# Prelude of a two-layer adaLN transformer: modulation row finished by pairs of K-tiles, first gate products pair by pair, first FFN step's weighing moved to its end

**Profiler page.** One profiled execution on the slowest core, in us unless ns is written; L12 is line 12 of the kernel. 1 busy time (PEld: TensorE's weight loads), 2 busy tenths in 40 slices (PEclk: granted clock), 3 DMA queues, 4 the chain that ended last, 5 costly groups with the idle time before them and its releaser, 6 DMA issues.

```text
span 1208.9 us, 20283 instructions
## 1 busy us (share of the span) xinstructions
PE 1150.4 (95%) x7856; PEld 1057.9 (88%) x7856; DVE 872.1 (72%) x1302; ACT 530.8 (44%) x681; POOL 64.6 (5%) x79
## 2 busy tenths in 40 slices
PE   6899999999997899999989999999999987999998
PEld 6899999898886789999979999998989866999996
DVE  7788788878765777666777888787886377645445
ACT  2334433445556443443354334435456545334432
POOL 2011110100000000000001101110000000000000
PEclk9899999989998899999989999999999788999999
DMA  9799889934611657778747998895551053765561
GB/s 305 255 309 315 295 300 331 323 115 142 188 39 53 208 186 250 231 238 273 262 141 257 303 329 303 296 326 172 180 175 53 18 201 120 235 207 167 169 203 70
DMA packets 160368, 258.35 MB, mean 214 GB/s; under 512 B 8365, under 2 KB 127277, under 8 KB 160319
## 3 DMA queue, kind: packets, MB, share of 16 engines
q1 hardware_dynamic: 140739, 182.25, 45.8%
q0 software_dynamic: 19584, 75.50, 18.5%
HBM read 256.56 MB, written 1.05 MB: 213 GB/s over the span
## 4 chain that ended last, share of the span: by engine, by line
PE 82%; DVE 9%; ACT 5%; DVEq 2%; issue 1%; DMA 1%; ACTq 0%; POOL 0%; POOLq 0%
PE bank L1079 17%; PE bank L1080 17%; PE bank L1081 17%; PE bank L1137 8%; PE bank L1138 7%; PE bank L1141 7%; DVE wlo L733 2%; PE bank L1337 2%; PE bank L1097 1%; DVE acc L691 1%; PE bank L1256 1%; ACT whi L431 1%; DMA ada<-in_w_ada_dram 1%; ACT hhi L473 1%; PE bank L1106 1%
## 5 line engine op out<-in xcount | busy, mean ns | idle before, releaser
L431 ACT ACTIVATE whi<-raw 128x2048 fp32r<-128x2048 f32 (+1 forms) x174 | 321.7, 1850 | 38.8 <-DMA raw<-in_w_up_dram 12.7
L733 DVE TENSOR_TENSOR wlo<-raw,whi 128x2048 fp32r<-128x2048 f32 (+2 forms) x130 | 281.7, 2198 | 27.1 <-ACT whi L431 25.9
L1079 PE MATMUL bank<-hhi,whi 128*128 128x256 f32 (+1 forms) x1008 | 288.3, 286 | 0.0
L1080 PE MATMUL bank<-hlo,whi 128*128 128x256 f32 (+1 forms) x1008 | 286.3, 284 | 0.0
L1081 PE MATMUL bank<-hhi,wlo 128*128 128x256 f32 (+1 forms) x1008 | 286.1, 284 | 0.0
L1079 PEld LDWEIGHTS bank<-hhi,whi 128*128 128x128 f32 (+1 forms) x1008 | 193.5, 192 | 2.4 <-issue 2.0
L1080 PEld LDWEIGHTS bank<-hlo,whi 128*128 128x128 f32 (+1 forms) x1008 | 193.5, 192 | 0.5 <-issue 0.5
L1081 PEld LDWEIGHTS bank<-hhi,wlo 128*128 128x128 f32 (+1 forms) x1008 | 193.5, 192 | 0.0
L479 ACT ACTIVATE eb<-bank 128x512 f32<-128x512 f32 x44 | 26.3, 597 | 367.5 <-PE bank L1141 367.5
L1137 PE MATMUL bank<-hhi,whi 128*128 128x256 f32 x736 | 185.5, 289 | 0.0
L1138 PE MATMUL bank<-hhi,wlo 128*128 128x256 f32 x736 | 184.6, 288 | 0.0
(11 more groups left out here) (187 smaller groups left out, 1377.9 us busy)
## 6 DMA issues: line engine op xcount, KB each, us to landing
ada<-in_w_ada_dram POOLq DMA_DIRECT2D x68, 1024.0 KB, 5.9
raw<-in_w_gate_dram SPq DMA_DIRECT2D x44, 1024.0 KB, 5.7
raw<-in_w_up_dram SPq DMA_DIRECT2D x44, 1024.0 KB, 7.1
raw<-in_w_down_dram SPq DMA_DIRECT2D x44, 1024.0 KB, 6.5
raw<-in_w_in_dram SPq DMA_DIRECT2D x28, 1024.0 KB, 6.2
raw<-in_w_out_dram SPq DMA_DIRECT2D x8, 512.0 KB, 3.4
raw<-in_w_out_dram SPq DMA_DIRECT2D x4, 1024.0 KB, 5.0
LG<-in_b_ada_dram SPq DMA_DIRECT2D x6, 512.0 KB, 8.2
```

What stands on the lines that cost most here:

```text
L431: last = act.activation(dst, src, ACT.Copy)
L733: last = dve.tensor_tensor(dst, src, hi.bitcast(F32), ALU.subtract)
L1079: pe.matmul(ps, l_hi, r_hi, start=first, stop=False)
L1080: pe.matmul(ps, l_hi, r_lo, start=False, stop=False)
```

**Old kernel.**

| | before |
|---|---|
| time, median of 3 runs (lowest to highest) | 1218.68 us (1216.43 to 1225.04) |
| the profiled execution: time, span in the trace | 1210.57 us, 1208.9 us |
| busy share of the span: TensorE (PE), VectorE (DVE), ScalarE (ACT) | 95%, 72%, 44% |
| moved by DMA from 10 to 20, 20 to 30, 30 to 40, 40 to 50 us | 338, 341, 318, 186 GB/s |
| TensorE busy from 0 to 10, 40 to 50, 50 to 60, 60 to 70 us | 1.85, 5.54, 10.00, 10.00 us |
| granted TensorE clock in 40 to 50, 50 to 60, 60 to 70 us | 0.66, 0.83, 1.00 |
| median from issue to landing of a 1 MB chunk of `w_ada` | 5.9 us |
| VectorE idle ahead of the split at 264.84 us, in the first mixing stage | 6.13 us |

**Computes.**

```python
cond = jax.nn.silu(c)
for l in range(DEPTH):
    mod = jnp.einsum('bd,de->be', cond, w_ada[l]) + b_ada[l]
    sh1, sc1, g1, sh2, sc2, g2, sh3, sc3, g3 = [m[:, None, :] for m in jnp.split(mod, N_MOD, axis=-1)]
    h = modulate(rms_norm(x, norm_ffn1[l]), sh1, sc1)          # h * (1 + sc1) + sh1
    x = x + 0.5 * g1 * swiglu(h, w_gate1[l], w_up1[l], w_down1[l])
    h = modulate(rms_norm(x, norm_mix[l]), sh2, sc2)
    x = x + g2 * token_mixing(h, w_in[l], ...)
    h = modulate(rms_norm(x, norm_ffn2[l]), sh3, sc3)
    x = x + 0.5 * g3 * swiglu(h, w_gate2[l], w_up2[l], w_down2[l])
```

**Change tried.** The even-odd scheme of the prelude goes. Six chunks are dotted with the conditioning vector as the loaded operand and the chunk's 256 columns moving, so that the product is a row in PSUM; ScalarE copies the row and TensorE turns it into two columns (`turn_row`). Chunks 1 and 2 are still weighed by VectorE. Chunks are loaded in the order 0, 4, 1, 5, 2, 6, 3, 7, so that shift and scale of two K-tiles come together; VectorE modulates h two K-tiles at a time (`first_pair`), and the first gate products run in four groups of two K-tiles (`gate_pair`), behind all dot products in TensorE's order. The loads of the first gate and up pieces wait for chunks 1 and 3. The turned x goes from PSUM to `hTf` unscaled, by ScalarE. The first FFN step is taken out of the loops; its two `ada` chunks are weighed by VectorE at its end, behind the splits of the next gate and up pieces, and the loop's second step begins with its own weighing. The alibi tables move to the first mixing stage; mask scratch moves out of `xn`.

```diff
+        pre_ada = {0: ada[:, 0, :, :], 4: ada[:, 1, :, :], 1: pre_heads[0], 5: pre_heads[1],
+                   2: LGs..., 6: ada[:, 0, :, :], 3: ada[:, 1, :, :], 7: pre_heads[0]}
+        WEIGHED = (1, 2)
+        DOTTED = (0, 4, 5, 6, 3, 7)
 # SyncE
-            sp.wait_ge(ada_full[0], 16)
-            gate_up(0, 0, 0, v_gate, v_up)
+            sp.wait_ge(pre_full[1], 16)
+            fill(0, 0, chunk_cols(raw[0]), v_gate[:, 0:KT, 0:CW])
+            sp.wait_ge(pre_full[3], 16)
+            fill(1, 0, chunk_cols(raw[1]), v_up[:, 0:KT, 0:CW])
 # GpSimd
+            for m in (0, 4, 1, 5, 2, 6, 3, 7):
+                if m in (6, 3):
+                    pool.wait_ge(row_done, DOTTED.index(0 if m == 6 else 4) + 1)
+                if m == 7:
+                    pool.wait_ge(pre_used, 1)
+                pool.dma_start(pre_ada[m], v_ada[:, 0:KT, m * CW:(m + 1) * CW]).then_inc(pre_full[m], 16)
 # ScalarE
+            (squares and roots of x, copy_row(0), turned x to hTf)
+            copy_row(4)
+            copy_row(5)
+            first_high(0)
+            first_high(1)
+            copy_row(6)
+            first_high(2)
+            copy_row(3)
+            split_hi(0, 0)
+            copy_row(7)
+            first_high(3)
+            act.sem_inc(hhi_ready, TT)
+            split_hi(1, 0)
 # VectorE
+            def first_pair(p):
+                ks = slice(2 * p, 2 * p + 2)
+                dve.wait_ge(sums_done, p + 1)
+                dve.tensor_tensor(both(modAB[:, :])[:, :, ks], both(PRE_SUMS[p][:, 0:4]), biasL[:, 0:2, ks], ALU.add)
+                dve.scalar_tensor_tensor(modA[:, ks], modA[:, ks], 1.0, colL[:, ks, N_MOD], ALU.add, ALU.mult)
+                dve.wait_ge(raw_h, 2 * TT)
+                for k in (2 * p, 2 * p + 1):
+                    last = dve.tensor_scalar(hTf[:, k, :], hTf[:, k, :], modA[:, k:k + 1], modB[:, k:k + 1], ALU.mult, op1=ALU.add)
+                last.then_inc(first_h, 1)
+                dve.wait_ge(first_hi, p + 1)
+                dve.tensor_tensor(hlo[:, ks, :], hTf[:, ks, :], hhi[:, ks, :].bitcast(F32), ALU.subtract).then_inc(first_lo, 1)
...
+            weigh_chunk(1)
+            first_pair(0)
+            first_pair(1)
+            weigh_chunk(2)
+            first_pair(2)
+            split_lo(0, 0)
+            first_pair(3)
...
+                opening = l == 0 and which == 0
+                if opening:
+                    ffn_step(l, which, 0, True, turn(l, U_FFN[which] + 1), False)
+                    weigh_two(l, 0)
+                with dve.Fori(1 if opening else 0, MID if last_ada else NF - 1) as i:
...
+                    if l == 0 and n in (0, 1):
+                        alibi(n)
 # TensorE
             def dot_chunk(m):
-                for j in range(CT):
-                    for k in range(KT):
-                        last = pe.matmul(PS[3][:, m * CT + j:m * CT + j + 1], pre_ada[m][:, 0, k, j * P:(j + 1) * P], cT[:, k:k + 1],
-                                         start=k == 0, stop=k == KT - 1)
+                for k in range(KT):
+                    last = pe.matmul(PRE_ROWS[n % 2][0:1, 0:CW], cT[:, k:k + 1], pre_ada[m][:, k, :], start=k == 0, stop=k == KT - 1)
+                last.then_inc(row_done, 1)
+            dot_chunk(0)
+            turn_h(0, 0)
+            dot_chunk(4)
+            turn_row(0)
+            turn_row(4).then_inc(sums_done, 1)
+            dot_chunk(5)
+            sum_ada(1, [0], PRE_SUMS[1], 0, pre_acc[1])
+            turn_row(5).then_inc(sums_done, 1)
+            dot_chunk(6)
+            sum_ada(2, [0], PRE_SUMS[2], 0, pre_acc[2])
+            turn_row(6).then_inc(sums_done, 1)
+            dot_chunk(3)
+            dot_chunk(7)
+            turn_row(3)
+            turn_row(7).then_inc(sums_done, 1)
+            for p in range(4):
+                last = gate_pair(p)
+            last.then_inc(g_done, 1)
```

More of the change, by code:

```diff
@@ L71, in build @@
     assert MID == 3 and KT * N_MOD == ADA_L * CT
-    ADA_PRE = 1
+    ADA_PRE = 0
     ADA_TURNS = (NF + 2 + NF, NF + 1)
@@ L150, in build @@
         GATE_BIAS = (0, 1, 0)
[L152 to L155, removed]
+        pre_heads = [heads[:, 8 * k:8 * k + 8, :] for k in range(2)]
+        pre_ada = {0: ada[:, 0, :, :], 4: ada[:, 1, :, :], 1: pre_heads[0], 5: pre_heads[1],
+                   2: LGs[:, :].rearrange("p (k n) -> p k n", k=KT), 6: ada[:, 0, :, :], 3: ada[:, 1, :, :], 7: pre_heads[0]}
+        WEIGHED = (1, 2)
+        DOTTED = (0, 4, 5, 6, 3, 7)
+        pre_acc = {1: acc[:, 0:1, :], 2: acc[:, 1:2, :]}
+        pre_row = lambda m: eb[0:1, 4 * S + DOTTED.index(m) % 2 * CW:4 * S + (DOTTED.index(m) % 2 + 1) * CW]
         rows = vs[0:N_MOD + 4, :, :]
@@ L164, in build @@
         e1 = eb[:, GRP * S:GRP * (S + P)].rearrange("p (h s) -> p h s", h=GRP)
[L165 to L170, removed]
+        pT_ = pT[:, :, :, :].rearrange("p a h t -> p (a h t)")
+        disti, dm4, dm16, strict_i, upper_i = (pT_[:, k * S:(k + 1) * S].bitcast(I32) for k in range(5))
+        upper_i = upper_i[:, 0:P]
+        distf, maskC, ge0, tmpf = selb[:, 0:S], sqr[:, 0, :], rqk[:, 0, :], rqk[:, 1, :]
         PS = [ctx.enter_context(nc.psum_tensor(f"bank{i}", [P, HALF], F32)) for i in range(8)]
@@ L174, in build @@
         GB, UB0, UB1, SB_ = PS[4], PS[5], PS[6], PS[7]
+        PRE_SUMS = (PS[3], PS[5], PS[6], PS[3])
+        PRE_ROWS = (PS[1], PS[2])
         PROJ = [PS[0], PS[1], PS[7]]
@@ L183, in build @@
         ada_full = [sem(f"ada_full{k}") for k in range(2)]
-        pre_full = [sem(f"pre_full{m}") for m in range(6)]
+        pre_full = {m: sem(f"pre_full{m}") for m in pre_ada}
+        pre_used = sem("pre_used")
+        row_done = sem("row_done")
+        row_read = sem("row_read")
+        raw_h = sem("raw_h")
+        sums_done = sem("sums_done")
+        first_h = sem("first_h")
+        first_hi = sem("first_hi")
+        first_lo = sem("first_lo")
+        gate_first = sem("gate_first")
         ada_used = [sem(f"ada_used{k}") for k in range(2)]
@@ L450, in boundary @@
                     act.preload_act_table(ACT.Silu)
-                if l == 0 and n == 0:
-                    split_hi(0, 0)
                 high_of_h(l, n)
-                if l == 0 and n == 0:
-                    split_hi(1, 0)
             def high_of_h(l, n):
@@ L473, in high_of_h, with ffn_step @@
                     act.activation(hhi[:, :, t * P:(t + 1) * P], hTf[:, :, t * P:(t + 1) * P], ACT.Copy).then_inc(hhi_ready, 1)
-            def ffn_step(l, which, i, ahead, after):
+            def ffn_step(l, which, i, ahead, after, gated=False):
                 base = turn(l, U_FFN[which])
@@ L478, in ffn_step @@
                 act.wait_ge(g_done, n + 1)
-                act.activation(silu, GB[:, :], ACT.Silu).then_inc(silu_ready, 1)
+                if gated:
+                    act.activation(silu[:, 0:S], GB[:, 0:S], ACT.Silu)
+                    act.activation(silu[:, S:2 * S], SB_[:, 0:S], ACT.Silu).then_inc(silu_ready, 1)
+                else:
+                    act.activation(silu, GB[:, :], ACT.Silu).then_inc(silu_ready, 1)
                 split_hi(2, i + base)
@@ L487, in ffn @@
             def ffn(l, which, after):
-                with act.Fori(0, NF - 1) as i:
+                if l == 0 and which == 0:
+                    ffn_step(l, which, 0, True, turn(l, U_FFN[which] + 1), True)
+                with act.Fori(1 if l == 0 and which == 0 else 0, NF - 1) as i:
                     ffn_step(l, which, i, True, turn(l, U_FFN[which] + 1))
@@ L569, in stick_exps, with copy_row, first_high @@
                     act.activation(part, part, ACT.Exp).then_inc(a_ready, 1)
+            def copy_row(m):
+                act.wait_ge(row_done, DOTTED.index(m) + 1)
+                if m in (6, 3):
+                    act.sem_inc(ada_used[m % 2], 1)
+                act.activation(pre_row(m), PRE_ROWS[DOTTED.index(m) % 2][0:1, 0:CW], ACT.Copy).then_inc(row_read, 1)
+            def first_high(p):
+                act.wait_ge(first_h, p + 1)
+                act.activation(hhi[:, 2 * p:2 * p + 2, :], hTf[:, 2 * p:2 * p + 2, :], ACT.Copy).then_inc(first_hi, 1)
             act.wait_ge(tables, 1)
             act.preload_act_table_set("natural_log_exp_and_others")
+            act.wait_ge(x_in, 16)
+            for t in range(TT):
+                act.activation(xn[:, t, :], xs[:, t, :], ACT.Square, accum_out=ss[:, t, 0:1])
+                root(t, [D])
+            act.preload_act_table(ACT.Silu)
+            copy_row(0)
+            for t in range(TT):
+                for half in range(2):
+                    act.wait_ge(tp_done, 2 * t + half + 1)
+                    act.activation(hTf[:, 4 * half:4 * half + 4, t * P:(t + 1) * P], TPB[t][half][:, :].rearrange("p (k s) -> p k s", k=4),
+                                   ACT.Copy).then_inc(raw_h, 1)
+            copy_row(4)
[10 more added lines that the diff above has]
+            split_hi(1, 0)
             for l in range(L):
```

(123 more changed lines are left out.)

**Estimate beforehand.** The core waits for the modulation before the first gate product, and TensorE never stops behind it. With 10 us won in the prelude and about 10 to 11 lost in the second step, it predicted 1217 us, range 1208 to 1225.

**Effect.** Slower: a run takes 0.83% more time than it did.

| | before | after |
|---|---|---|
| time, median of 8 runs (lowest to highest) | 1219.0 us (1214.8 to 1225.04) | 1230.61 us (1224.55 to 1234.4) |
| the profiled execution: time, span in the trace | 1210.57 us, 1208.9 us | 1224.55 us, 1221.9 us |
| first gate product starts | 50.06 us | 47.48 us |
| load of the second step's up piece is issued | 54.07 us | 53.30 us |
| second step: VectorE starts to weigh | 70.49 us | 81.60 us |

The changed kernel is slower: ratio 1.0083, 95% interval 1.0059 to 1.0108. The two profiled spans differ by 13.0 us.

The account below looks back on a forecast made before the run.

Parts of the forecast that it names:

- The loss in the second step: Second FFN step: late weighing frees the ada slots late; TensorE waits some 11 us, about 10 to 11 us lost.
- The gain in the prelude: Prelude: loads set the pace, last chunk near 35 us, first gate product near 40 instead of 50.06; about 10 us saved.
- A dot product of 7.0 us becomes one of 3.5: Prelude: a chunk's dot product of 7.0 us becomes eight products with 256 columns moving, estimated at 3.5 us.
- The dates that hung on it: Into the second step: up load leaves near 46 us, weighing ends near 64, down products start near 81 against 80.46.
- The refill: Ada slots before the second step's weighing: next two chunks land some 7.5 us after the slots are free, near 72.
- The low clock: Second step: TensorE restarts at the low clock after its wait; with a 10 us refill, some 5 us together.
- the rival: Strongest way to slower, second step: 10 us refill plus low clock cost some 5 us, ending at 1224; no separate chance.
- the sum: Prelude and second step together: 10 us won and about 10 to 11 us lost.
- the slack that VectorE was said to have: Steps after the second: VectorE's later steps have slack; no size given.
- the alibi tables fit into the mixing stage: Mixing stage: the moved alibi tables fit the 6.13 us idle time there.

**Why the prediction was wrong.**

The forecast was 1217 us in a range of 1208 to 1225; the kernel took 1230.61 us, 0.83% slower than before by the ratio of 1.0083. That is inside the band of 1%, which was given a chance of 0.88, but outside the range. The main cause of the slowdown is the first FFN step's weighing, moved behind the splits of the next gate and up pieces: with that alone undone the changed kernel took 1216.72 us against 1215.9 us (ratio 0.9985), and with that alone done the kernel before took 1238.65 us (ratio 1.0148).

- **The loss in the second step: right in kind.** The prediction said that the late weighing frees the `ada` slots late, that the next two chunks then hold VectorE, and that TensorE waits some 11 us for `gulo`. It waited 13.45 us. With the late weighing kept at full length and the slots freed early the wait was 3.8 us, so the refill, not VectorE's work, makes most of it. With the weighing's arithmetic left out and the slots still freed late it was 11.9 us in the profiled execution; five of that kernel's ten runs were about 12 us or more faster than that one, and how long they waited is open.
- **The gain in the prelude: the step that failed.** The loads were to set the pace, the last chunk to land near 35 us and the first gate product to start near 40 us, which had to bring 10 us. The landing came about as foretold, near 36 us. The first gate product came at 47.48 us, a gain of 2.6 us, and at 47.52 to 49.36 us in three more traces with the same prelude. So the serial work behind the last landing was priced at 5 us and took over 11: not the loads but the order set the pace. VectorE stood for ScalarE inside the first pairs (2.89 us idle) and began to weigh chunk 2 only at 32.00 us, so TensorE stood 3.81 us, and the next dot product took 5.30 us instead of 3.62. The gate piece's split waited in ScalarE's order behind the copy of that product. With this dot product put ahead of the wait (and the first step weighing first) the gate products began at 44.00 us and the kernel took 1211.94 us against 1215.9. The 4 us from there to the 40 of the forecast were not tested; in that trace the split still stood behind the weighing of chunk 2, which again began only at 32.06 us.
- **A dot product of 7.0 us becomes one of 3.5: right for the new one, no fixed price for the old.** The new ones took 3.62 us where TensorE had not stood still before. But 7.0 us is not what the old scheme costs each time: in the same trace of the kernel before, the last such dot product ahead of the modulation took 3.71 us.

```profile
39.54 3.71 PE L1097 MATMUL bank<-cT,ada 128*128 128x1 f32 x32
```

- **The dates that hung on it.** The second up load left at 53.30 us, not near 46; the weighing ended at 72.05 us, not near 64; the down products of the second step began at 90.63 us, not near 81. Most of the 10 us of error in this last date is the 7.5 us missed in the prelude.
- **The refill was sized too short.** Some 7.5 us were given from the end of the weighing to the next; it was 9.55 us. By the Trainium skill, page "DMA: Bandwidth & Descriptors", section "Anatomy of one DMA", a transfer on GpSimd's path costs about 2.0 us and its bytes at 436 GB/s, which gives an estimate of 4.4 us for one chunk. Here the two chunks issued from 72.77 us took 5.7 and 7.8 us to land, so the measurement is the one to use.
- **The low clock stood in the rival and not in the sum.** While TensorE was idle the granted clock fell to 0.50, the lower of its two levels (1.2 GHz), and the first products after the wait came every 0.43 us instead of 0.235: from the second step's down products to the third step's gate the loss grew from 10.2 to 12.84 us, 2.7 us more. The Trainium skill, page "TensorE: Matmul & The Clock Gate", section "What's actually happening", calls the half rate the default that activity lifts; the trace agrees, with 0.50 until 94 us and 1.00 from 98 us on.
- **The sum.** Ten us won and 10 to 11 lost make 0 to 1 us slower than the 1218.68 us of the table, not the 1217 us forecast. The prelude (7.5 us), the refill (2.1) and the low clock (2.7) together are 12.3 of the 13.6 us by which the forecast was off. The last two are what the rival named, and near its 5 us; what neither it nor the sum had was the missing gain.
- **What held.** On balance later steps added next to nothing (12.84 us behind at the third step, 13.0 at the end), in line with the slack that VectorE was said to have there. That the alibi tables fit into the mixing stage was not tested by itself: with only the weighing put back they were still there, and no cost shows.

**What to carry to other kernels.**

Consuming a buffer is also what asks for the next load: work moved "to the end of the step" moves the refill with it, and the bill comes one step later, where an engine that takes its work in program order stands for the data (9.55 us here). Before a serial part is called bound by its loads, walk each engine's order in it for a wait that holds back work that is ready: here one line moved in TensorE's order brought the first gate product to 44.00 us, from 49.09 us in the kernel that differs in this line alone. And compare prices of one kind of work within a trace before building on one: the same dot product took 7.0 us three times and 3.71 us once.

**What the runs showed of the hardware.**

- A request for two 1 MB chunks made 6.2 us sooner (66.61 instead of 72.77 us) was served only 1.5 us sooner, while three weight pieces were on their way and the DMA moved 362 GB/s: the two took 10.5 and 12.4 us to land, against 5.7 and 7.8 us for the later request. The median from issue to landing of such chunks in the whole program was 5.9 us.
- With one column as the loaded operand and 256 columns moving, the eight products of a chunk took 3.6 us with the granted clock at 1.00 and 5.30 us where it was 0.50 from 38 to 41 us, after TensorE had stood 3.81 us. With 128 x 128 loaded and one column moving they took 7.0 us three times and 3.71 us once in one trace, with 1.00 listed for the clock each time; so these rows show no price of the one layout over the other, and what made the three slower is not shown.
